# Gate and up products of the routed experts as three products of float32r parts

### What is the reference?

```python
shared = jnp.dot(jax.nn.silu(jnp.dot(xf, ws_gate)) * jnp.dot(xf, ws_up), ws_down)

def step(acc, inp):            # per expert e, with its tokens
    tok, wb, e = inp
    xb = xf[tok]
    hb = jax.nn.silu(jnp.dot(xb, we_gate[e])) * jnp.dot(xb, we_up[e])
    yb = jnp.dot(hb, we_down[e]).astype(jnp.float32)
    return acc.at[tok].add(wb[:, None] * yb), None
```

### What does the change do?

Gate and up of the routed experts are now done like down: high parts by ScalarE (in three pieces, into one of two buffers), low parts by VectorE (seven of the eight pieces) and GpSimd (one of them), written over the float32 weights in the ring. The gathered rows get a high part from ScalarE and a low part from VectorE; the norm's gain is multiplied in earlier, when the rows are normalised. The high part of the hidden rows moves from VectorE to ScalarE. Gate and up of a slot are refilled after the gate and up product of its expert, down after its down product. The scatter of an expert comes one turn later in GpSimd's order, and the loop holds six turns instead of three. The shared expert and the last expert's down product stay in plain float32.

```diff
+        def split_gate_up_low(eng, waiter, ex, part, done):
+            waiter.wait_ge(gu_high_ready, 3 * ex.n + part + 1)
+            s, ks = expert_slot(ex), slice(*GU_PARTS[part])      # ((7, 8), (0, 3), (3, 7))
+            low_of(eng, ffn_parts(s, low_t)[0][:, :, ks, :], ffn_parts(s)[0][:, :, ks, :],
+                   gu_high[ex.half][:, :, ks, :]).then_inc(done, 1)
...
             def expert_gate_up(ex):
-                wait_expert(pe, ex)
                 pe.wait_ge(gT_ready, ex.n + 1)
-                gate_up(ex.n + T, lambda k: xgT[ex.buf][:, k, :], expert_slot(ex))
...
+                for k in range(K):
...
+                    mm(dst, high, w_h[:, :, k, :], start=(k == 0), stop=False)
+                    mm(dst, high, w_l[:, :, k, :], start=False, stop=False)
+                    ins = mm(dst, low, w_h[:, :, k, :], start=False, stop=(k == K - 1))
+                ins.then_inc(gu_done, 1)
...
+            def refill(ex):                                      # SyncE
+                sp.wait_ge(gu_done, ex.n + (T - 2))
+                expert_gate_up(ex)
+                if ex.i is not None or ex.c > NSLOT:
+                    before = Expert(ex.c - 1, ex.i)
+                    sp.wait_ge(down_done, ex.n + (T - 3))
+                    expert_down(before)
...
+            def turn(ex):                                        # ScalarE
+                    rows_to_high(ex.next(1))
+                hidden_to_high(ex.next(-1))
+                    split_gate_up_high(ex.next(1))
+                silu(ex.n + T)
+                scale_rows(ex.next(-1))
+                    split_down_high(ex)
...
             def turn(ex):                                        # VectorE
-                if ex.i is not None or ex.c + 1 < E:
-                    store_gT(ex.next(1))
-                store_hidT_parts(ex.next(-1))
-                split_down_low(nc.vector, v, ex.next(-1), 0, down_low_dve)
-                ahead = ex.i is not None or ex.c + AHEAD < E
-                if ahead:
-                    one_hot(ex.next(AHEAD))
+                split_down_low(nc.vector, v, ex.next(-1), 0, fd_low_dve)
+                    rows_to_low(ex.next(1))
+                hidden_to_low(ex.next(-1))
+                    split_gate_up_low(nc.vector, v, ex.next(1), 1, gu_low_dve)
                 slot_weight(ex)
+                    split_gate_up_low(nc.vector, v, ex.next(1), 2, gu_low_dve)
                 product(ex.n + T)
+                    one_hot(ex.next(AHEAD + 1))
+                    store_places(ex.next(AHEAD))
...
+            def turn(ex):                                        # GpSimd
+                    scatter(ex.next(-2))
+                split_down_low(nc.gpsimd, g, ex.next(-1), 1, fd_low_pool)
+                    split_gate_up_low(nc.gpsimd, g, ex.next(1), 0, gu_low_pool)
+                    gather(ex.next(3))
```

More of the change, by code:

```diff
@@ L53 @@
 NSLOT = 3
+TURNS = 6
+K_DVE = 7
 SLOT = 3 * K * FF
@@ L185, in build, with at_expert @@
             y_low_t = at("y_low", 6 * S)
+        with ExitStack() as experts:
+            def at_expert(name, words, dt=F32R):
+                return experts.enter_context(nc.sbuf_tensor(name, [P, words], dt))
+            low_t = at_expert("ring_low", NSLOT * SLOT)
+            rows_high_t = [None, None]
+            rows_low_t = [None, None]
+            for i in range(2):
+                rows_high_t[i] = at_expert(f"rows_high{i}", K * CAP)
+                rows_low_t[i] = at_expert(f"rows_low{i}", K * CAP)
+            at_expert("over_hidden", K * S - 4 * K * CAP, F32)
+            at_expert("over_sums", T * D, F32)
+            gu_high0_t = at_expert("gate_up_high0", 2 * K * FF)
+            at_expert("over_pairs_rest", NPAIR * S - 2 * T * D, F32)
+            at_expert("over_routing", 3 * HALF, F32)
+            fd_high_t = at_expert("fd_high", 2 * D)
+            at_expert("over_work_rest", HALF, F32)
+            at_expert("over_tables", 6 * S, F32)
+            gu_high1_t = at_expert("gate_up_high1", 2 * K * FF)
         ring = sb("ring", NSLOT * SLOT)
@@ L264, in build @@
         xg = [view(v_t, i * D, D) for i in range(3)]
-        xgT = [view(xT_t, i * D, K, P)[:, :, 0:CAP] for i in range(3)]
+        xgT = view(xT_t, 0, K, P)[:, :, 0:CAP]
         h_s = view(xT_t, 3 * D, FF)
@@ L269, in build @@
         y_s = [view(pairs_t, i * D, D) for i in range(3)]
-        down_high, down_low = view(down_high_t, 0, 2, D), view(down_low_t, 0, 2, D)
+        fd_high = view(fd_high_t, 0, 2, D)
+        gu_high = [view(t, 0, 2, K, FF) for t in (gu_high0_t, gu_high1_t)]
+        rows_high = [view(t, 0, K, CAP) for t in rows_high_t]
+        rows_low = [view(t, 0, K, CAP) for t in rows_low_t]
+        g2_rows = view(mask_t, 0, D)
         hid_high, hid_low = view(hid_high_t, 0, 2, P), view(hid_low_t, 0, 2, P)
@@ L347, in build @@
         dst_copied = sem("row_index_copied")
-        ring_loaded = [sem(f"ring_loaded{i}") for i in range(NSLOT)]
+        gu_loaded = [sem(f"gate_up_loaded{i}") for i in range(NSLOT)]
+        fd_loaded = [sem(f"down_loaded{i}") for i in range(NSLOT)]
+        g2_loaded = sem("norm2_gain_loaded")
         ones_ready = sem("ones_ready")
@@ L585, in _, with load_gate_up, load_down @@
                 if n == 1:
[L586 to L595, removed]
-                w = slot(n)
-                load(n, w[:, 0:K * FF], gate.rearrange("(p k) f -> p (k f)", k=K))
-                load(n, w[:, K * FF:2 * K * FF], up.rearrange("(p k) f -> p (k f)", k=K))
-                load(n, w[:, 2 * K * FF:], down.rearrange("(p c) d -> p (c d)", c=2))
+                    sp.dma_start(mask_t[:, :], a["masks"]).then_inc(second_loaded, 16)
+            def load_gate_up(n, gate, up):
+                w = slot(n)
+                for i, src in enumerate((gate, up)):
+                    sp.dma_start(w[:, i * K * FF:(i + 1) * K * FF], src.rearrange("(p k) f -> p (k f)", k=K)
+                                 ).then_inc(gu_loaded[n % NSLOT], 16)
+            def load_down(n, down):
+                sp.dma_start(slot(n)[:, 2 * K * FF:], down.rearrange("(p c) d -> p (c d)", c=2)
+                             ).then_inc(fd_loaded[n % NSLOT], 16)
             wait_split(sp, L_SHARED - 1)
             sp.wait_ge(gate_done, NM)
-            load_ffn(L_SHARED, a["ws_gate"][0], a["ws_up"][0], a["ws_down"][0])
+            load_gate_up(L_SHARED, a["ws_gate"][0], a["ws_up"][0])
+            load_down(L_SHARED, a["ws_down"][0])
             def store_xn2(t):
@@ L812, in split_down_high @@
             def split_down_high(ex):
-                wait_expert(act_e, ex)
-                if isinstance(ex.n, int) and ex.n == 0:
-                    act_e.wait_ge(gu_done, T)
-                else:
-                    act_e.wait_ge(down_done, ex.n + T)
-                _, w = ffn_parts(expert_slot(ex))
-                high_of(nc.scalar, down_high, w).then_inc(down_high_ready, 1)
-            silu(T)
-            split_down_high(Expert(0))
+                wait_down(act_e, ex)
+                if ex.i is not None or ex.c:
+                    act_e.wait_ge(down_done, ex.n + T)
@@ new lines, in split_down_high, with split_gate_up_high @@
+                high_of(nc.scalar, fd_high, ffn_parts(expert_slot(ex))[1]).then_inc(fd_high_ready, 1)
+            def split_gate_up_high(ex):
+                wait_gate_up(act_e, ex)
+                if isinstance(ex.n, int) and ex.n == 1:
+                    act_e.wait_ge(stream_stored, 16 * T)
+                else:
+                    act_e.wait_ge(gu_done, ex.n + (T - 1 if ex.i is not None or ex.c else T))
+                w = ffn_parts(expert_slot(ex))[0]
+                for ks in GU_PARTS:
+                    high_of(nc.scalar, gu_high[ex.half][:, :, slice(*ks), :], w[:, :, slice(*ks), :]
+                            ).then_inc(gu_high_ready, 1)
@@ new lines, in rows_to_high, with hidden_to_high @@
+            def rows_to_high(ex):
+                act_e.wait_ge(g_turned, ex.n + 1)
+                act_e.wait_ge(gu_done, T if isinstance(ex.n, int) and ex.n < 2 else ex.n + (T - 1))
+                high_of(nc.scalar, rows_high[ex.half],
+                        bank2(0).rearrange("p (j q) -> p j q", q=P)[:, :, 0:CAP]).then_inc(rows_high_ready, 1)
+            def hidden_to_high(ex):
+                act_e.wait_ge(hid_turned, ex.n + (T + 1))
+                act_e.wait_ge(down_done, ex.n + T)
+                high_of(nc.scalar, hid_high[:, :, 0:CAP],
+                        bank(3, FF).rearrange("p (c q) -> p c q", q=P)[:, :, 0:CAP]).then_inc(hid_high_ready, 1)
@@ new lines, in _ @@
+            split_gate_up_high(Expert(0))
+            rows_to_high(Expert(0))
+            rows_to_high(Expert(1))
+            split_down_high(Expert(0))
+            split_gate_up_high(Expert(1))
+            silu(T)
+            def turn(ex):
+                if ex.i is not None or ex.c + 1 < E:
+                    rows_to_high(ex.next(1))
+                hidden_to_high(ex.next(-1))
```

(72 more changed lines are left out.)

147 lines of the change are left out of this document (89 added, 58 removed).

### What does the profiler show before the change?

How to read it: one execution, slowest core, us unless ns; L and a number is a source line. 1 busy time by engine, 2 the same in 40 slices (tenths; PEclk the granted TensorE clock), 3 DMA queues, 4 the chain that set the end, 5 groups by cost and what they waited for, 6 DMA issues and landing times.

```text
span 1338.9 us, 16963 instructions
## 1 busy us (share of the span) xinstructions
PE 1255.9 (94%) x5168; PEld 773.6 (58%) x5169; DVE 591.1 (44%) x1386; ACT 408.7 (31%) x591; POOL 502.6 (38%) x438
## 2 busy tenths in 40 slices
PE   6898989999999999999999999999999999999993
PEld 4676766666888787445555454555555455545541
DVE  6778766666234333553323333333333333333320
ACT  4333335444323222012222222222222222222220
POOL 5335321000033310035445454555555555535542
PEclk9999989999999999999999999999999999989997
DMA  5211210000222236169989898999999899989983
GB/s 192 99 63 63 95 47 1 1 1 1 95 87 105 67 129 264 51 233 320 307 289 327 303 323 284 332 335 339 332 329 325 303 336 332 321 277 330 329 292 89
DMA packets 56293, 279.52 MB, mean 209 GB/s; under 512 B 6554, under 2 KB 6682, under 8 KB 31258
## 3 DMA queue, kind: packets, MB, share of 16 engines
q1 hardware_dynamic: 44922, 243.17, 47.9%
q0 software_dynamic: 11328, 35.79, 12.1%
HBM read 257.57 MB, written 25.69 MB: 212 GB/s over the span
## 4 chain that ended last, share of the span: by engine, by line
PE 75%; DMA 12%; DVE 8%; issue 1%; ACT 1%; SPq 1%; POOL 0%; POOLq 0%
PE banks L1669 28%; DMA ring<-in_we_down 11%; PE banks L1515 5%; PE banks L1517 5%; PE banks L1516 5%; PE banks L1580 4%; PE banks L1769 4%; PE banks L1771 4%; PE banks L1770 3%; PE banks L1486 3%; PE banks L1547 3%; PE banks L1559 2%; DVE w_low L454 2%; DVE work L921 1%; PE banks L1542 1%
## 5 line engine op out<-in xcount | busy, mean ns | idle before, releaser
L1669 PE MATMUL banks<-ring,xT 128*96 128x512 f32 x1024 | 461.0, 604 | 17.6 <-DMA ring<-in_we_down 17.5
L1669 PEld LDWEIGHTS banks<-ring,xT 128*96 128x96 f32 x1024 | 166.2, 167 | 265.6 <-issue 245.2
L1429 POOL DMA_INDIRECT sum_rows<-pairs,work x64 | 138.0, 2157 | 117.5 <-issue 117.5
L454 POOL TENSOR_TENSOR down_low<-ring,down_high 128x1024 fp32r<-128x1024 f32 x63 | 175.5, 2786 | 0.0
L1515 PE MATMUL banks<-w_high,x_high 128*128 128x512 f32 x384 | 155.0, 404 | 9.8 <-DVE w_low L454 7.7
L1517 PE MATMUL banks<-w_high,x_low 128*128 128x512 f32 x384 | 151.7, 395 | 0.0
L1516 PE MATMUL banks<-w_low,x_high 128*128 128x512 f32 x384 | 151.5, 395 | 0.0
L454 POOL TENSOR_TENSOR w_low<-ring,w_high 128x512 fp32r<-128x512 f32 x44 | 67.2, 1549 | 216.3 <-ACT w_high L451 216.0
L790 ACT ACTIVATE xT<-banks 96x256 f32<-96x256 f32 (+1 forms) x68 | 25.8, 380 | 397.8 <-PE banks L1669 397.8
L1141 DVE TENSOR_TENSOR xT<-xT,banks 96x256 f32<-96x256 f32 (+1 forms) x68 | 28.4, 417 | 264.8 <-ACT xT L790 264.8
L1206 DVE TENSOR_TENSOR xT<-banks,small 128x384 f32<-128x384 f32 x128 | 65.4, 553 | 159.5 <-PE banks L1486 159.5
(11 more groups left out here) (170 smaller groups left out, 1529.0 us busy)
## 6 DMA issues: line engine op xcount, KB each, us to landing
ring<-in_we_gate SPq DMA_DIRECT2D x64, 1024.0 KB, 5.4
ring<-in_we_up SPq DMA_DIRECT2D x64, 1024.0 KB, 7.5
ring<-in_we_down SPq DMA_DIRECT2D x64, 1024.0 KB, 10.8
ring<-in_w_in SPq DMA_DIRECT2D x10, 2048.0 KB, 9.5
ring<-in_w_out SPq DMA_DIRECT2D x2, 2048.0 KB, 11.0
xs<-in_x SPq DMA_DIRECT2D x4, 512.0 KB, 5.6
ring<-in_w_branch_b SPq DMA_DIRECT2D x2, 1024.0 KB, 5.0
xn_rows<-prob SPq DMA_DIRECT2D x4, 512.0 KB, 5.3
```

The source lines that it names most:

```text
L454: return eng.tensor_tensor(dst, src, high.bitcast(F32), ALU.subtract)
L1429: move_rows(ex, lambda rows: nc.gpsimd.indirect_dma_start(out=sum_rows[:, :], out_offset=bass.IndirectOffsetOnAxis(ap=dst_b[0:rows, ex.buf ...
L1669: ins = mm(bank(2)[0:m].rearrange("p (s f) -> p s f", s=2), lhs(k), w[:, :, k, :], start=(k == 0), stop=(k == K - 1))
```

### What were the times without the change?

| what | value |
|---|---|
| median of 3 runs | 1339.34 us (1334.46 to 1348.2) |
| span of the profiled execution | 1338.9 us |
| TensorE matmul busy, whole span | 1255.9 us (94%) |
| VectorE, ScalarE, GpSimd busy, whole span | 591.1, 408.7, 502.6 us |
| TensorE's granted clock, 900 to 1100 us | 0.99 of full speed |
| DMA rate, 900 to 1100 us | 326 GB/s |
| TensorE's wait for a load of down weights ahead of gate and up, 900 to 1200 us | 7.3 us in 5 times |
| whole chain that ended last | PE 75%, DMA 12%, DVE 8% |

### Faster or slower?

The edit cost 3.2% of the run time.

The changed kernel takes 1384.1 us (median of 4 runs, 1382.3 to 1384.8) beside 1343.8 us of the kernel before, a ratio of 1.032 (95% interval 1.027 to 1.036): slower by some 40 us. The prediction said 1320 us.

A forecast was written before the change was run, and what follows sets the result against it. DMA (10.74 us), GpSimd (10.7) and the copy-and-subtract loop (10 to 10.5), imperfectly overlapped, were to give 11.15 us per turn. 63 x 0.39 = 25 us gained, some 6 given back: 1339 - 19 = 1320 us, between 1292 and 1350.

The forecast's parts named there:

- TensorE gives back 1.4 us per expert: Gate and up products per expert: 24 products of 0.228 us, 5.5 us, replace 16 passes of 6.87 us.
- The DMA engines need 10.74 us per expert and bound the gain: Weight loads, gathers and scatters per expert stay at 10.74 us of the 11.54 us turn, allowing 0.8 us gain.
- GpSimd's cycle is 9.3 + 1.4 = 10.7 us: GpSimd's turn: 9.3 us without its 2.2 us of waiting, plus 1.4 us for half a down_low more.
- The copies and subtractions make a loop of 10 to 10.5 us: From the down product's end through copies, subtractions and silu product: about 11 us in line, partly overlapped with the next turn.
- 8.7 were predicted: VectorE's work per turn, with 3.5 pieces of 1.23 us added, comes to about 8.7 us.
- Loads queue earlier, as gate and up are freed before the down product: Weight loads of each expert: earlier queueing may bring DMA near its floor; no separate size given.
- The strongest way to the other side: GpSimd or the copy-and-subtract chain sets the turn at 12 us, TensorE waiting for four engines; about 1372 us.
- Slower by over 1%: Whole kernel's time grows by over 1%: chance 0.15, beside 0.58 for faster by over 1%, 0.27 within 1%.
- The start and end: Longer start, with the first split before the first product, and the end give back some 6 us of the gain.

### Why was the prediction wrong?

It expected 1320 us (1292 to 1350); the kernel took 1384 us beside 1344 us before. The main cause is GpSimd: its two subtractions in each turn, one of them new, leave its chain of work no room, and VectorE's and GpSimd's instructions hold each other up (by 3.9 and 1.5 us per turn). With both moved to VectorE and nothing else changed the kernel took 1272.0 us, 0.942 of the kernel before.

**TensorE gives back 1.4 us per expert.** Right with all subtractions on VectorE, where the granted clock was 0.99 from 900 to 1100 us: the float32r products follow each other by 0.23 us there, and TensorE's busy time fell by 87 us, 1.4 per expert. In the changed kernel it fell by 45 us, half of that. The granted clock was 0.93 from 900 to 1100 us in place of 0.99: TensorE waited 1.9 us before a turn at 1008 us, and the next seven products came 0.43 us apart, those after them 0.23.

**The DMA engines need 10.74 us per expert and bound the gain.** Right as a limit, somewhat too high in size: with both subtractions on VectorE they were full and the turn was 10.45 us. The changed kernel didn't reach it: its DMA engines were busy for 90.8%.

**GpSimd's cycle is 9.3 + 1.4 = 10.7 us.** This is the step that failed. The sum took each instruction at the duration that it had while VectorE seldom ran beside it. In the changed kernel the cycle was 12.0 us, with 1.8 us of waiting for another engine in 25 turns together. The added subtraction was no surprise (the two took 3.6 us in line); the term that the sum put at nothing is the standing still: without it the cycle would be about 10.5 us, by an estimate from these durations. GpSimd's one-column copy took 2.15 us in place of 0.6, standing behind VectorE's 128x1536 subtraction, and that subtraction took 5.64 us in place of 1.75, standing behind GpSimd's two. Where GpSimd's subtractions were replaced by memsets of the same length, for which the profile lists no input, VectorE's subtraction took 1.76 us and the kernel 1348 us, a ratio of 1.002 in place of 1.032: the blocking is worth 3.0%, as much as the kernel lost. Without any work in their place it took 1288 us, 0.954: another 4.8% go with having work in GpSimd's order, and eat what the float32r products would have gained. How much of that is its length, and how much the scatters that land later (9.3 us in the median with the memsets, 5.4 in the changed kernel), stays open.

The traces show a subtraction of VectorE with both inputs in SBUF held up beside subtractions of GpSimd (5.64 us beside the two in the changed kernel, up to 3.26 beside the scratch ones), none drawn out beside a memset (1.23 us for 1024 columns), and GpSimd's copy ending 0.03 us after VectorE's subtraction. In 12 of 25 turns of the changed kernel GpSimd's record starts first and VectorE stands still; in the other 13 VectorE's record starts first, by 0.45 us in the turn at 1011 us, and it is still VectorE that stands still. What settles who goes first stays open. The blocking alone doesn't settle the time: the memsets drew out none of VectorE's instructions and still cost 64 us.

**The copies and subtractions make a loop of 10 to 10.5 us.** Each duration was about right where nothing blocked (1.89 us for ScalarE's 2048 columns, 1.22 for VectorE's 1024), and with VectorE doing all the subtractions the turn was 10.45 us, so the loop was no longer than that. What was missed is that VectorE's part contains GpSimd's time as well: VectorE was busy for 11.4 us a turn where 8.7 were predicted, and 3.9 of them it stood still.

**Loads queue earlier, as gate and up are freed before the down product.** Right in direction, far too small in weight. With the slots freed whole, as before, the new kernel took 1460.5 us, 1.081: ScalarE waited 3.7 us in each turn for gate and up, which it now needs a turn earlier than TensorE did.

**The strongest way to the other side** was named as GpSimd or the chain setting the turn at 12 us, for 1372 us. The turn came out at 12.0 us, but that the number fits is luck: the reason given was that TensorE waits for four engines in every turn, and not that two of them block each other. Slower by over 1% was given a chance of 0.15. The start and end were put at 6 us; it was about 10 (40 us less 30 us of turns).

### What carries over to other kernels?

Before work is split between VectorE and GpSimd, place the subtractions of both in time. Here a two-input one of VectorE that met two of GpSimd took 5.64 us in place of 1.75, and GpSimd's next copy 2.15 in place of 0.6; where such instructions meet, add their durations in both chains. GpSimd, which issues the gathers, was on the path here (13% of the chain that ended last) although it looked half busy (49%): add such an engine's waits for issue to its work (88 us of the 300 here), and try it with its elementwise work taken away. Here the slower helper's 3.6 us per turn cost 7.8% of the kernel, and giving them to VectorE, which did them in 1.9 us, made a loss of 3% a gain of 6%.

### What did the runs show of the hardware that was not expected?

- The blocking went both ways within one turn: VectorE lost 3.9 us to GpSimd (5.64 in place of 1.75) and GpSimd then about 1.5 us to VectorE (2.15 in place of 0.6).
- The long duration moved with the place and not with the shape: with the sizes of VectorE's two pieces exchanged, the 1536 columns took 1.74 us as the second piece, and the 2048 columns as the first took 5.6 us in the 12 turns in which they met GpSimd's subtractions and 2.3 in the 12 others.
- Two subtractions of GpSimd in a row both went ahead of the one of VectorE that was waiting, in all 25 turns looked at.
- Where VectorE did all subtractions of weights, scratch subtractions of 4.6 us in line on GpSimd cost about as much as memsets of 5.0 us (1.073 against 1.067). They drew out VectorE's subtractions by about 0.8 us per turn in all, and the memsets by nothing.
- The DMA engines were kept full in one kernel: with all subtractions on VectorE they moved 107 MB in 300 us, 357 GB/s, where the kernel before had 323 GB/s at 93%.
- A scatter that adds to memory took 5.4 us to land in the changed kernel and 8.9 us with GpSimd's subtractions left out. Since the next one waits for it, its landings had 38% of that kernel's chain; what makes them later was not tried.
